# An encoder layer on 8 cores: the first half of the third head's input product is made during the early modulation

## The chip, the cores and the metric

The kernel runs on the 8 cores of one Trainium2 chip, the same program on each. Every core computes 64 of the 512 positions of the output, and nothing is exchanged between them. The metric is the device time of one execution, in microseconds (us), as the slowest of the 8 cores gives it. Less is better.

## The reference, cut to what matters

The reference is one layer of a streaming encoder, in float32, with D_MODEL = 2048, 8 recurrent heads of 256 channels and D_FF = 5632. The part around the change:

```
mod = silu(c) @ ada_w + ada_b                 # 6 vectors of 2048: sh1, sc1, gt1, sh2, sc2, gt2
h = rms_norm(x, g) * (1 + sc1) + sh1
z = h @ w_in + b_in                           # its first 2048 columns: 8 heads of 256
xr = causal_dwconv(x_rnn, conv_w, conv_b)     # 4 taps
r = sigmoid(xr @ wa + ba); i = sigmoid(xr @ wx + bx)      # per head
a = exp(8 * r * log_sigmoid(lam)); inp = sqrt(1 - a*a) * i * xr; y = scan(a, inp)
```

Behind it come the gates, pooling, projections, and the gated MLP. Together they read each weight once.

## The kernel before, in words

**Weights.** All weights come through SP's one DMA queue as units of 1 MB, in the order that `stream()` (line 133) writes out, into ring slots. `slots()` (line 152) gives each unit its slot; SP starts a load only when the unit that had the slot is used up (`load`, line 490, `used`, line 418), and the loads behind it wait too. In the early part and the head stage the modulation units (`ada`, i, q) have seven or eight slots, the head's input units ("x", h, half) have three (`X_SLOTS`), and the gate weights ("g", h, 0), half a MB, have one of their own (`G_SLOT`).

**Products.** Products are made in three passes of rounded parts. ScalarE (ACT) writes the high part of a unit (`high`, line 861) into one of two slots, VectorE (DVE) the low part (`weight_low`, line 1156), and TensorE (PE) then makes three matmuls for each tile: `window_quarter` (line 636) is 24 matmuls of 512 columns, a quarter of a head's input product. ("x", h, 0) is the half with the first 8 tiles of h, ("x", h, 1) that with the last 8.

**Early part.** The modulation's first four blocks (i = 0 to 3, `EARLY`) are vector products: PE sums the units of `PE_EARLY` (`unit_sum`, line 599), DVE multiplies and adds the others into `acc` (`macs`, line 1177), `acc_sum` (line 618) adds that, ACT keeps the sums (`keep_sums`, line 870), PE turns them (`reduce`, line 626), and DVE adds the bias (`modulation`, line 1183). Blocks 0 and 1 make h's tiles 0 to 7 possible, blocks 2 and 3 tiles 8 to 15 (`h_half` on ACT, line 876, with the conversion of one x unit in its middle; `h_low` on DVE, line 1152). In between PE already makes the first halves of heads 0 and 1 (`FIRST_HALVES`, line 91).

**Head stage.** Then a period for each head h follows, with one of the eight late modulation blocks in it (i = 4 + h). Its order is written out by hand for each engine. ACT: `z_out(h)`, `seed(h)`, `high(keys[0])`, `keep_sums`, `lru_decay(h-1)`, `high(keys[1])`, `lru_square`, `xr_high(h)`, `high(keys[2])`, `lru_root(h-1)`, `keep_rec(h-1)`. DVE: convolution, low parts, `lru_input(h-1)`, `xr_low(h)`, `lru_var(h-1)`, `modulation`, `lru_rooted`, `lru_scan(h-1)`, with multiply-adds of modulation units between. PE: `lru_gates(h-1)` (24 matmuls), the rest of the modulation block, four quarters of head h+1, two unit sums. `period_keys(h)` (line 125) names the units that a period converts: before, ("x", h+1, 1), ("g", h, 0), ("x", h+2, 0).

**Banks.** PSUM has 8 banks. Before, the early modulation sums use banks 5 and 6 (`ada_bank`, line 349), the z accumulators banks 0 to 2 and 4 (`z_bank`, line 358), the late modulation bank 3, and the gates banks 4 to 7 (`GATE_BANK`).

Of the kernel before, what the change touches and what calls it, by code (L numbers as in the profile page):

```python
# [19 lines left out]
ACT = mybir.ActivationFunctionType  # L20

CORES = 8
P = 128
SEQ, D, D_FF = 512, 2048, 5632
HEADS, TAPS, FFN_TAPS = 8, 4, 3
# [62 lines left out]
BLOCKS += [m * 2 + q for m in (GT1, SH2, SC2, GT2) for q in range(2)]  # L88

assert len(BLOCKS) == EARLY + HEADS  # L90
FIRST_HALVES = {(2, 0): ("x", 0, 0), (2, 3): ("x", 1, 0)}
PE_EARLY, PE_LATE = (1, 3, 4, 6, 7), (2, 4, 7)


# [30 lines left out]
def period_keys(h):  # L125

    gr = units_of(("gr", 0))
    if h == HEADS - 1:
        return gr[1:2] + [("g", h, 0)] + gr[2:]
    return [("x", h + 1, 1), ("g", h, 0), gr[0] if h == HEADS - 2 else ("x", h + 2, 0)]  # L130


def stream():


    s = []
    for i in range(EARLY):
        for q in range(AQ):
            s += [("ada", i, q)]
            if (i, q) in FIRST_HALVES:  # L140
                s += [FIRST_HALVES[i, q]]
    s += [("x", 0, 1)]
    for h in range(HEADS):
        ada = [("ada", i, q) for i, q in ada_of(h)]
        keys = period_keys(h)
        s += ada[:1] + keys[:1] + ada[1:3] + keys[1:2] + ada[3:5] + keys[2:3] + ada[5:] + keys[3:]
    for chunk in chunks()[1:]:
        s += units_of(chunk)
    return s
# [55 lines left out]
def build(nc):  # L205
# [40 lines left out]
    with ctx:  # L246
# [101 lines left out]

        def ada_bank(i):

            return 5 + i % 2 if i < EARLY else MOD_BANK

        def mod_out(i, b, n, step=1):

# [2 lines left out]

        def z_bank(i):

            return GATE_BANK if i == 3 else i % 3  # L360

        def z_bank_before(i):

# [215 lines left out]
        def _(pe):  # L579
# [56 lines left out]
            def window_quarter(h, half, part):  # L636

                key = ("x", h, half)
                if part == 0:
                    weights_ready(key)  # L640
                order = [(m, k) for m in range(2) for k in range(NT // 2)]
                if h == 0:

                    order = [(m, k) for k in range(NT // 2) for m in range(2)]
                for m, k in order[part * NT // 2:(part + 1) * NT // 2]:
                    i, t = 2 * h + m, half * NT // 2 + k
                    if t == 0 and z_bank_before(i) is not None:
                        pe.wait_ge(seeded, z_bank_before(i) + 1)
                    if h == 0 and m == 0:
                        pe.wait_ge(h_lo_ready, t + 1)  # L650
                    mm = three_w(ps[:, z_bank(i)], *parts(key, k, HC, m * P, (m + 1) * P), h_hi[:, t], h_lo[:, t],
                                 start=t == 0, stop=t == NT - 1)
                if part == 1:
                    mm.then_inc(unit_done, 1)
# [5 lines left out]
            def lru_gates(h):  # L660
                key = ("g", h, 0)
                weights_ready(key)
                pe.wait_ge(xr_lo_made, h + 1)
                if h:
                    pe.wait_ge(gates_made, h)
                else:
                    pe.wait_ge(seeded, 4)
                for gate in range(2):
                    for m in range(2):
                        for k in range(2):  # L670
                            mm = three_w(ps[:, GATE_BANK + 2 * gate + m], *parts(key, 2 * gate + k, HC, m * P, (m + 1) * P),
                                         xr_hi[:, k], xr_lo[:, k], start=k == 0, stop=k == 1)
                mm.then_inc(unit_done, 1)

# [126 lines left out]
            unit_sum(3, 1)  # L801
            reduce(2)
            window_quarter(1, 0, 1)
            for q in PE_EARLY[1:]:
                unit_sum(3, q)
            acc_sum(3)
            reduce(3)
            window_half(0, 1)
            for h in range(HEADS):
                i = EARLY + h  # L810
                if h:
                    lru_gates(h - 1)
                    unit_sum(i - 1, 7)
                    acc_sum(i - 1)
                if h == HEADS - 1:
                    product(CH[0], 0)
                    reduce(i - 1)
                    product(CH[0], 1)
                    unit_sum(i, 2)
                    lru_gates(h)  # L820
                    unit_sum(i, 4)
                    product(CH[0], 2)
                    product(CH[0], 3)
                    unit_sum(i, 7)
                    acc_sum(i)
                    continue
                if h:
                    window_quarter(h + 1, 0, 0)
                    reduce(i - 1)
                    window_quarter(h + 1, 0, 1)  # L830
                window_quarter(h + 1, 1, 0)
                unit_sum(i, 2)
                window_quarter(h + 1, 1, 1)
                unit_sum(i, 4)
# [25 lines left out]
        def _(act):  # L860
# [54 lines left out]
            def lru_decay(h):  # L915

                act.wait_ge(unit_done, w_at[("g", h, 0)] + 1)
                if h:
                    act.wait_ge(scanned, h)
                    act.wait_ge(rec_kept, h)  # L920
                for m in range(2):
                    a = act.activation(decay[:, m], ps[:, GATE_BANK + m], ACT.Sigmoid, bias=col("ba", 2 * h + m))
                a.then_inc(r_made, 1)
                for m in range(2):
                    a = act.activation(inp[:, m], ps[:, GATE_BANK + 2 + m], ACT.Sigmoid, bias=col("bx", 2 * h + m))
                a.then_inc(gates_made, 1)
                act.wait_ge(rate_ready, 1)
                act.wait_ge(r_made, h + 1)
                for m in range(2):
                    a = act.activation(var[:, m], decay[:, m], ACT.Tanh, scale=small["rate"][:, 2 * h + m:2 * h + m + 1])  # L930
                a.then_inc(tanh_made, 1)
                act.wait_ge(tanh_made, h + 1)
                for m in range(2):
                    a = act.activation(decay[:, m], decay[:, m], ACT.Exp, scale=small["neg_rate"][:, 2 * h + m:2 * h + m + 1])
                a.then_inc(decay_made, 1)
# [116 lines left out]
            h_half(0, ("x", 0, 0))  # L1052
            high(("x", 1, 0))
            keep_sums(2)
            keep_sums(3)
            high(("x", 0, 1))
            h_half(1, ("x", 1, 1))
            act.wait_ge(h_lo_ready, NT)
            for h in range(HEADS):
                keys = period_keys(h)  # L1060
                z_out(h)
                seed(h)
                if h:
                    high(keys[0])
                    keep_sums(EARLY + h - 1)
                    lru_decay(h - 1)
                high(keys[1])
                if h:
                    lru_square(h - 1)
                xr_high(h)  # L1070
                if h == HEADS - 1:
                    lru_root(h - 1)
                high(keys[2])
                if 0 < h < HEADS - 1:
                    lru_root(h - 1)
                if h:
                    keep_rec(h - 1)
# [62 lines left out]
        def _(v):  # L1140
# [261 lines left out]
            for i in range(EARLY):  # L1402
# [3 lines left out]
                for q in range(AQ):  # L1406
                    if q in (0, 4) and 1 <= i <= 2:
                        first = 8 * (i - 1) + q
                        scale_x(range(first, first + 4))
                    macs(i, q)  # L1410
                    if (i, q) == (0, 1):
                        lru_rates()
                    if (i, q) == (1, 2):
                        modulation(0)
                    if (i, q) == (0, 4):
                        v.wait_ge(sum1, 1)
                        v.tensor_scalar(rstd1, ps[:, 0], 1.0 / D, EPS, ALU.mult, ALU.add).then_inc(var1, 1)
                    if (i, q) == (0, 6):
                        v.wait_ge(std1, 1)
                        step(v.reciprocal(rstd1, rstd1))  # L1420
                    if (i, q) == (2, 1):
                        for t in range(3):
                            h_low(t)
                        weight_low(("x", 0, 0))
                    if (i, q) == (2, 3):
                        for t in range(3, 8):
                            h_low(t)
                    if (i, q) == (2, 5):
                        weight_low(("x", 1, 0))
                    if (i, q) == (3, 5):  # L1430
                        modulation(2)
                        gain1(1)
# [9 lines left out]
            for h in range(HEADS):  # L1442
# [4 lines left out]
                if h:  # L1447
                    macs(*ada[1])
                convolve(h)
                if h:  # L1450
                    weight_low(keys[0])
                    lru_input(h - 1)
                macs(*ada[3])
                xr_low(h)
# [133 lines left out]
```

## Time and profile before

| | us |
|---|---|
| median of 3 runs | 1141.76 |
| lowest, highest | 1138.82, 1142.21 |
| the profiled execution, its own time | 1145.8 |
| its span, first to last instruction, slowest core | 1144.0 |
| PE busy, DVE busy, ACT busy (of the span) | 1008.5, 796.2, 595.0 |
| DMA moved | 369.42 MB, mean 323 GB/s |

The profile is one execution. A page of it is of the slowest core, here core 4; the trace has all eight. "PEclk" is the share of TensorE's full clock that was granted. A row of a timeline gives start, duration, engine, line, operation, output and inputs, the number of merged instructions, and in brackets the idle time before it and what ended it. DMA share is the mean busy share of 16 DMA engines.

### The profile page before, as it was taken

The numbers are of one execution on the slowest core, as the hardware profiler recorded it, in microseconds if no ns is written. First come the engines' busy times: TensorE is split into PE (matmuls) and PEld (weight loads), VectorE is DVE, ScalarE is ACT, GpSimd is POOL, SyncE is SP. The second block draws the span as 40 slices with busy tenths as digits, with TensorE's granted clock in tenths as the row PEclk, the third lists the DMA queues.
The fourth block names the chain that finished last, engine by engine and source line by source line (L and its number), as shares of the span: only waits on it lengthen the run. The fifth ranks groups of instructions, "written<-read, shape, count | busy, mean of one in ns | idle before, by whom it ended". The sixth has DMA issues, their size and how long they took to land.

```text
span 1144.0 us, 11188 instructions; the slowest of 8 cores (1118.0 to 1144.0 us)
## 1 busy us (share of the span) xinstructions
PE 1008.5 (88%) x4424; PEld 604.1 (53%) x4424; DVE 796.2 (70%) x731; ACT 595.0 (52%) x542; POOL 28.2 (2%) x38
## 2 busy tenths in 40 slices
PE   4659699999999776879999999999998989888988
PEld 1116367776777433546556545555454445444454
DVE  2554489778778874867998887797576556756572
ACT  2140435653565638666776666674355334544352
POOL 0000000000000000250000000000000000000000
PEclk9759698888899988988999999999998999989989
DMA  9999999888989979998999999999999999999995
GB/s 291 340 343 335 343 329 320 274 281 294 322 271 327 337 271 316 309 327 272 341 344 338 345 341 342 338 343 342 341 338 347 335 345 347 333 346 346 335 341 186
DMA packets 55200, 369.42 MB, mean 323 GB/s; under 512 B 7884, under 2 KB 9836, under 8 KB 11116
## 3 DMA queue, kind: packets, MB, share of 16 engines
q1 hardware_dynamic: 55148, 368.70, 95.7%
q8 instruction: 35, 0.57, 0.2%
q14 instruction: 17, 0.14, 0.1%
HBM read 368.16 MB, written 0.52 MB: 322 GB/s over the span
## 4 chain that ended last, share of the span: by engine, by line
PE 31%; DMA 17%; DVE 6%; ACT 4%; POOL 2%; issue 1%; DVEq 0%; ACTq 0%; POOLq 0%
DMA raw<-w_ua 14%; PE ps L589 9%; PE ps L590 9%; PE ps L591 9%; DVE w_lo L1161 5%; ACT w_hi L868 3%; DMA raw<-w_pa 2%; DMA raw<-w_wo 2%; PE ps L738 2%; POOL win_a L537 1%; PE ps L759 1%; POOL win_b L537 1%; PE ps L754 0%; POOL pooled L543 0%; PE ps L778 0%
## 5 line engine op out<-in xcount | busy, mean ns | idle before, releaser
L1161 DVE TENSOR_TENSOR w_lo<-raw,w_hi 128x2048 fp32r<-128x2048 f32 (+1 forms) x209 | 467.8, 2254 | 125.1 <-ACT w_hi L868 124.5
L868 ACT ACTIVATE w_hi<-raw 128x2048 fp32r<-128x2048 f32 (+1 forms) x209 | 389.4, 1879 | 180.8 <-DMA raw<-w_ua 86.3
L590 PE MATMUL ps<-w_hi,h_hi 128*67 128x512 f32 (+2 forms) x704 | 286.2, 407 | 0.0
L591 PE MATMUL ps<-w_lo,h_hi 128*67 128x512 f32 (+2 forms) x704 | 285.4, 405 | 0.0
L589 PE MATMUL ps<-w_hi,h_hi 128*67 128x512 f32 (+1 forms) x480 | 196.3, 409 | 40.5 <-DVE w_lo L1161 40.2
L1175 DVE SCALAR_TENSOR_TENSOR acc<-raw,cact,acc 128x1024 f32<-128x1024 f32 x92 | 118.0, 1283 | 64.5 <-DMA raw<-ada_w 62.8
L591 PEld LDWEIGHTS ps<-w_lo,h_hi 128*67 128x67 f32 (+2 forms) x704 | 100.6, 143 | 69.6 <-issue 8.2
L590 PEld LDWEIGHTS ps<-w_hi,h_hi 128*67 128x67 f32 (+2 forms) x704 | 100.8, 143 | 61.9 <-issue 6.2
L589 PEld LDWEIGHTS ps<-w_hi,h_hi 128*67 128x67 f32 (+1 forms) x480 | 67.8, 141 | 100.6 <-DVE w_lo L1161 58.1
L589 PE MATMUL ps<-w_hi,h_lo 128*66 128x512 f32 (+1 forms) x224 | 93.1, 416 | 31.3 <-DVE w_lo L1161 31.3
L595 PE MATMUL ps<-h_hi,w_lo 128*128 128x512 f32 x256 | 110.7, 432 | 7.2 <-DVE h_lo L1154 3.9
L596 PE MATMUL ps<-h_hi,w_hi 128*128 128x512 f32 x256 | 107.6, 420 | 0.0
L597 PE MATMUL ps<-h_lo,w_hi 128*128 128x512 f32 x256 | 107.5, 420 | 0.0
L614 PE MATMUL ps<-raw,cact 128*32 128x512 f32 x352 | 57.1, 736 | 29.0 <-DMA raw<-ada_w 26.4
L738 PE MATMUL ps<-raw,uf 128*64 128x512 f32 x352 | 80.6, 599 | 0.0
L595 PEld LDWEIGHTS ps<-h_hi,w_lo 128*128 128x128 f32 x256 | 53.4, 209 | 34.0 <-issue 14.3
L874 ACT ACTIVATE sums<-ps 128x512 f32<-128x512 f32 x12 | 7.2, 600 | 107.8 <-PE ps L622 107.8
L589 PEld LDWEIGHTS ps<-w_hi,h_lo 128*66 128x66 f32 (+1 forms) x224 | 32.9, 147 | 57.5 <-DVE w_lo L1161 35.1
L597 PEld LDWEIGHTS ps<-h_lo,w_hi 128*128 128x128 f32 x256 | 53.4, 209 | 11.4
L596 PEld LDWEIGHTS ps<-h_hi,w_hi 128*128 128x128 f32 x256 | 53.7, 210 | 10.2
L1300 DVE TENSOR_TENSOR conv_l<-ps,par_ffn 128x256 f32<-128x256 f32 x11 | 4.7, 425 | 62.6 <-PE ps L759 62.5
L738 PEld LDWEIGHTS ps<-raw,uf 128*64 128x64 f32 x352 | 23.2, 136 | 43.1 <-issue 41.3
(158 smaller groups left out, 821.1 us busy)
## 6 DMA issues: line engine op xcount, KB each, us to landing
raw<-ada_w SPq DMA_DIRECT2D x96, 1024.0 KB, 18.7
raw<-w_ua SPq DMA_DIRECT2D x44, 1024.0 KB, 19.3
raw<-w_ul SPq DMA_DIRECT2D x44, 1024.0 KB, 20.7
raw<-w_dn SPq DMA_DIRECT2D x43, 1024.0 KB, 19.1
raw<-w_x SPq DMA_DIRECT2D x16, 1024.0 KB, 15.6
raw<-w_gr SPq DMA_DIRECT2D x16, 1024.0 KB, 11.8
raw<-w_gb SPq DMA_DIRECT2D x16, 1024.0 KB, 13.7
raw<-w_ga SPq DMA_DIRECT2D x16, 1024.0 KB, 14.4
```

The lines of the kernel that those rows point to most:

```text
L537: own.done(pool.tensor_tensor(dst[:, :, first:], src[:, :, first:], src[:, :, first - step:POOLED - step], ALU.add))
L589: pe.matmul(out, a_lo, b_hi, start=start, stop=False)
L590: pe.matmul(out, a_hi, b_hi, start=False, stop=False)
L591: return pe.matmul(out, a_hi, b_lo, start=False, stop=stop)
L595: pe.matmul(out, w_l, b_hi, start=start, stop=False)
L596: pe.matmul(out, w_h, b_hi, start=False, stop=False)
L597: return pe.matmul(out, w_h, b_lo, start=False, stop=stop)
L614: mm = pe.matmul(ps[j * TILE:(j + 1) * TILE, ada_bank(i)], small["cact"][:, t:t + 1].broadcast_to([P, TILE]), w[:, j * MC:(j + 1) * MC], s ...
L738: mm = pe.matmul(ps[half, DOWN_BANK + n], uf[:, g % 2, t], down_weights(key, t), start=g == 0 and t < 2, stop=g == GROUPS - 1 and t >= QT - 2)
L868: act.activation(hi, full, ACT.Copy).then_inc(hi_made, 1)
L1161: v.tensor_tensor(lo, full, hi.bitcast(F32), ALU.subtract).then_inc(lo_made, 1)
L1175: v.scalar_tensor_tensor(s, w, c, s, ALU.mult, ALU.add).then_inc(mac, 1)
```

## The change

The unit ("x", 2, 0) is loaded behind ("ada", 3, 0) and its product made among the sums of the fourth early block. So that banks are there, the early sums of blocks 0 and 2 go to bank 6 and of 1 and 3 to bank 5, head 2's accumulators are banks 7 and 6, and the first head's gates take banks 0, 1, 5 and 4. The order of units and of PE's work in the first two periods is new: ("x", 1, 1) comes one unit later, ("x", 2, 1) takes the place that ("x", 2, 0) had in period 0, ("x", 3, 0) is the only x unit of period 1, and the quarter (3, 0, 0) stands ahead of the second head's gates. A quarter (h, half, part) is a call of `window_quarter`.

```diff
-FIRST_HALVES = {(2, 0): ("x", 0, 0), (2, 3): ("x", 1, 0)}
+FIRST_HALVES = {(2, 0): ("x", 0, 0), (2, 3): ("x", 1, 0), (3, 0): ("x", 2, 0)}
...
+    if h < 2:
+        return [("g", h, 0), ("x", 2, 1) if h == 0 else ("x", 3, 0)]
...
+        if h < 2:
+            s += ada[:2] + ([("x", 1, 1)] if h == 0 else []) + ada[2:4] + keys[:1] + ada[4:5] + keys[1:] + ada[5:]
+            continue
...
-            return 5 + i % 2 if i < EARLY else MOD_BANK
+            return 6 - i % 2 if i < EARLY else MOD_BANK
...
-            return GATE_BANK if i == 3 else i % 3
+            return {3: 4, 4: 7, 5: 6}.get(i, i % 3)
+
+        def gate_bank(h, gate, m):
+
+            return (0, 1, 5, 4)[2 * gate + m] if h == 0 else GATE_BANK + 2 * gate + m
...
+                    if t == 0 and i == 5:
+                        pe.wait_ge(sums_kept, 3)
+                    if t == 0 and i in (6, 7):
+                        pe.wait_ge(gates_made, 1)
...
-                else:
-                    pe.wait_ge(seeded, 4)
+                if h < 2:
+                    pe.wait_ge(seeded, 4 + 2 * h)
+                    pe.wait_ge(sums_kept, EARLY)
...
-            for q in PE_EARLY[1:]:
-                unit_sum(3, q)
+            unit_sum(3, 3)
+            unit_sum(3, 4)
+            window_quarter(2, 0, 0)
+            unit_sum(3, 6)
+            unit_sum(3, 7)
             acc_sum(3)
             reduce(3)
+            window_quarter(2, 0, 1)
             window_half(0, 1)
-            for h in range(HEADS):
+            window_half(1, 1)
+            unit_sum(4, 2)
+            unit_sum(4, 4)
+            window_quarter(2, 1, 0)
+            lru_gates(0)
+            unit_sum(4, 7)
+            acc_sum(4)
+            window_quarter(2, 1, 1)
+            reduce(4)
+            unit_sum(5, 2)
+            for h in range(2, HEADS):
                 i = EARLY + h
-                if h:
-                    lru_gates(h - 1)
-                    unit_sum(i - 1, 7)
-                    acc_sum(i - 1)
+                if h == 2:
+                    window_quarter(3, 0, 0)
+                lru_gates(h - 1)
+                if h == 2:
+                    unit_sum(i - 1, 4)
+                unit_sum(i - 1, 7)
+                acc_sum(i - 1)
...
             keep_sums(2)
+            high(("x", 2, 0))
             keep_sums(3)
...
+                if h < 2:
+                    keys = [None] + keys
                 if h:
-                    high(keys[0])
+                    if h > 1:
+                        high(keys[0])
...
+                    if (i, q) == (3, 3):
+                        weight_low(("x", 2, 0))
```

ACT and DVE leave out the conversion of keys[0] in periods 0 and 1; the rest of their order is as before. From the third period's sums on, every engine's order is the old one.

## Rows read from the trace of the kernel before

**Rows 1.** Span and mean granted clock, three of the eight cores.

```profile
core 1: 1124.1 us, clock 0.934
core 4: 1144.0 us, clock 0.913
core 6: 1119.5 us, clock 0.943
```

**Rows 2.** Stretches of core 4: length, PE, PEld, DVE, ACT, POOL busy, PEclk, DMA share, GB/s.

```profile
172.00:314.00 142.00, 142.00 (x588) 105.06 (x587) 113.84 (x110) 75.96 (x89) 0.00 (x0) 0.81 0.92 298
...
330.00:340.00 10.00, 10.00 (x46) 8.32 (x47) 5.64 (x7) 7.96 (x9) 0.00 (x0) 1.00 1.00 313
```

**Rows 3.** The first of those stretches on core 6, same columns.

```profile
172.00:314.00 142.00, 142.00 (x679) 105.02 (x678) 125.10 (x123) 89.27 (x105) 0.00 (x0) 1.00 0.99 336
```

**Rows 4.** SP's timeline, core 4: the gate weights' loads of heads 1 to 3.

```profile
169.63 0.33 SPq L495 DMA_DIRECT2D raw<-w_lru  x1
...
207.48 0.33 SPq L495 DMA_DIRECT2D raw<-w_lru  x1
...
245.32 0.33 SPq L495 DMA_DIRECT2D raw<-w_lru  x1
```

**Rows 5.** SP's timeline, core 6: the same loads of heads 2 and 3.

```profile
201.87 0.33 SPq L495 DMA_DIRECT2D raw<-w_lru  x1
...
234.55 0.33 SPq L495 DMA_DIRECT2D raw<-w_lru  x1
```

**Rows 6.** The line of z_out, core 4 and core 6: durations, first and last start.

```profile
L896 ACT ACTIVATE z<-ps,par x16: 672/682/692, 149.0 to 385.6; 128x512 f32<-128x512 f32 x16
...
L896 ACT ACTIVATE z<-ps,par x16: 671/680/692, 148.6 to 362.5; 128x512 f32<-128x512 f32 x16
```

**Rows 7.** PE's timeline, core 4, from the early sums to the first gates.

```profile
121.73 1.93 PE L614 MATMUL ps<-raw,cact 128*32 128x512 f32 x8 [5.08 <-DMA raw<-ada_w]
...
134.02 0.77 PE L595 MATMUL ps<-h_hi,w_lo 128*128 128x512 f32 x1 [3.20 <-DVE h_lo L1154]
...
144.55 0.39 PE L596 MATMUL ps<-h_hi,w_hi 128*128 128x512 f32 x1
144.78 0.39 PE L597 MATMUL ps<-h_lo,w_hi 128*128 128x512 f32 x1
...
163.78 0.47 PE L595 MATMUL ps<-xr_hi,w_lo 128*128 128x512 f32 x1 [1.79 <-ACT xr L906]
```

**Rows 8.** ACT's timeline, core 4, from keep_sums(3) to keep_rec(0).

```profile
128.30 0.60 ACT L874 ACTIVATE sums<-ps 128x512 f32<-128x512 f32 x1 [26.07 <-PE ps L622]
...
135.50 1.90 ACT L868 ACTIVATE w_hi<-raw 128x2048 fp32r<-128x2048 f32 x1
...
148.99 1.27 ACT L896 ACTIVATE z<-ps,par 128x512 f32<-128x512 f32 x2 [6.16 <-PE ps L597]
...
166.33 1.92 ACT L868 ACTIVATE w_hi<-raw 128x2048 fp32r<-128x2048 f32 x1 [2.69 <-DMA raw<-w_x]
171.88 0.60 ACT L874 ACTIVATE sums<-ps 128x512 f32<-128x512 f32 x1 [3.63 <-PE ps L622]
...
199.66 0.32 ACT L950 ACTIVATE h_rec<-var 128x132 f32<-128x132 f32 x1 [9.55 <-DVE var L1259]
```

**Rows 9.** DVE's timeline, core 4: low parts of x units, and modulation(4).

```profile
142.92 2.28 DVE L1161 TENSOR_TENSOR w_lo<-raw,w_hi 128x2048 fp32r<-128x2048 f32 x1
...
163.27 2.28 DVE L1161 TENSOR_TENSOR w_lo<-raw,w_hi 128x2048 fp32r<-128x2048 f32 x1
...
186.37 0.16 DVE L1186 TENSOR_TENSOR mod<-ps,par 128x8 f32<-128x8 f32 x1
188.71 2.60 DVE L1175 SCALAR_TENSOR_TENSOR acc<-raw,cact,acc 128x1024 f32<-128x1024 f32 x2 [2.18 <-DMA raw<-ada_w]
191.23 2.28 DVE L1161 TENSOR_TENSOR w_lo<-raw,w_hi 128x2048 fp32r<-128x2048 f32 x1
```

**Rows 10.** Core 4, the two us about the first gates' end, columns of rows 2.

```profile
170.00:172.00 2.00, 2.00 (x13) 0.50 (x6) 1.96 (x4) 0.12 (x1) 0.00 (x0) 0.81 0.58 160
```

More of the change, by code:

```diff
@@ L670, in lru_gates @@
                         for k in range(2):
-                            mm = three_w(ps[:, GATE_BANK + 2 * gate + m], *parts(key, 2 * gate + k, HC, m * P, (m + 1) * P),
+                            mm = three_w(ps[:, gate_bank(h, gate, m)], *parts(key, 2 * gate + k, HC, m * P, (m + 1) * P),
                                          xr_hi[:, k], xr_lo[:, k], start=k == 0, stop=k == 1)
@@ L826, in _ @@
                     continue
-                if h:
+                if h > 2:
                     window_quarter(h + 1, 0, 0)
-                    reduce(i - 1)
-                    window_quarter(h + 1, 0, 1)
+                reduce(i - 1)
+                window_quarter(h + 1, 0, 1)
                 window_quarter(h + 1, 1, 0)
@@ L921, in lru_decay @@
                 for m in range(2):
-                    a = act.activation(decay[:, m], ps[:, GATE_BANK + m], ACT.Sigmoid, bias=col("ba", 2 * h + m))
+                    a = act.activation(decay[:, m], ps[:, gate_bank(h, 0, m)], ACT.Sigmoid, bias=col("ba", 2 * h + m))
                 a.then_inc(r_made, 1)
                 for m in range(2):
-                    a = act.activation(inp[:, m], ps[:, GATE_BANK + 2 + m], ACT.Sigmoid, bias=col("bx", 2 * h + m))
+                    a = act.activation(inp[:, m], ps[:, gate_bank(h, 1, m)], ACT.Sigmoid, bias=col("bx", 2 * h + m))
                 a.then_inc(gates_made, 1)
@@ L1449, in _ @@
                 convolve(h)
+                if h < 2:
+                    keys = [None] + keys
+                if h > 1:
+                    weight_low(keys[0])
                 if h:
-                    weight_low(keys[0])
                     lru_input(h - 1)
```

## The prediction

> **What bounds the kernel now.** I read the view of all cores first, then the stretches of the span, then the timelines of one head period. The cores differ by 20 us and more: core 4 needs 1144.0 us, core 1 1124.1, core 6 1119.5 [rows 1]. The stretch 172 to 314 us shows why. PE is busy through all of it on core 4, at a granted clock of 0.81, and gets 588 matmuls done while DMA is busy 0.92 of the time [rows 2]; core 6 at clock 1.00 gets 679 done with DMA at 0.99 [rows 3]. A head period can be read from SP: the gate weights of the next head go out when this head's gates are done, 37.84 us apart on core 4 [rows 4] and 32.68 on core 6 [rows 5]. A period loads 10.5 units. While DMA is saturated a unit takes 3.08 us: the landing of ("ada", 3, 6) ended PE's wait at 121.73 [rows 7] and that of ("x", 2, 1) ACT's at 166.33 [rows 8], 14.5 units apart. So DMA needs 32.4 us of a period. PE's order bounds core 4, and on core 6 PE and DMA are level. A lag is never won back: core 4 is 23.1 us behind core 6 at the last z_out [rows 6] and 24.5 at the end [rows 1]. So I work out how much later or earlier the third head's gates end, gates(2), where the old order is back, and add that to the end.
>
> A matmul of a quarter costs 0.23 us at full clock [rows 7], a quarter 5.5 us. At 0.81 I scale by the periods, 37.84 / 32.68: 6.4 us.
>
> **What the change removes from PE's path.** The half ("x", 2, 0), 48 matmuls, leaves the head stage. Its first quarter goes into the stretch where PE waited 5.08 us for the unit landing at 121.73, the second into the 3.20 us wait ahead of 134.02 and some us behind it [rows 7]. By itself that is worth up to 12.8 us on core 4.
>
> **What costs nothing.** The new `high` on ACT and `weight_low` on DVE, 1.9 and 2.3 us, stand where ACT idled 26.07 us [rows 8] and DVE waited for units. Swapped banks: the new waits on sums_kept are for sums kept by 128.9 us at the latest [rows 8] plus the shift below, and that on gates_made falls inside a longer wait below. SP's wait for the slot of ("x", 2, 0) ends with its second quarter, near 137 us, with some five units still in flight.
>
> **Step 1, h's second half comes later.** One MB goes ahead of the early units, and ("x", 1, 1) goes one further unit back. It landed 4 units behind 121.73, at 134.1, and ACT took it at 135.50 without waiting [rows 8]; now it lands 2 units later, at 140.2. ACT's conversion of it stands in the middle of the second h_half, so h's tiles 11 to 15, DVE's low part (142.92 before, [rows 9]) and z_out(0) (148.99, [rows 8]) move by 4.7 us. The bounds are 2 us (only ("x", 0, 1), one unit later, counts) and 6.4 us (the second quarter of ("x", 2, 0), whose slot the conversion needs, runs at the 1.2 GHz clock). I take 4.7: z_out(0) at 153.7.
>
> **Step 2, to the first late sums.** PE then makes ("x", 1, 1), 11 us, and two unit sums, 1 us each (half of the 1.93 at 1.2 GHz in [rows 7]), and is at the quarter (2, 1, 0) at 166.4. DVE has the low part of period 0's x unit 16.6 us behind z_out(0) (163.27 + 2.28 against 148.99, [rows 8, 9]): at 170.3. PE waits 3.9 us; before, it waited 1.79 for the seeds [rows 7]. Then a quarter, the first gates and the block's last sums. From the gates' start to keep_sums(4) it was 8.1 us [rows 7, 8]. At full clock keep_sums(4) comes at 183.9, 12.0 later than 171.88. At 0.81 from 170 us on, where that clock begins [rows 10], some 185.5: 13.6 later.
>
> **Step 3, the wait that decides.** The quarter (3, 0, 0) now stands close behind keep_sums(4), and its low part doesn't. In the unchanged order of ACT and DVE that part comes after keep_sums(4), the gates' sigmoids with two table loads, the next gate weights, xr_high(1), and on DVE lru_input(0), xr_low(1), lru_var(0) and multiply-adds. Before, that took from 171.88 [rows 8] to 191.23 + 2.28 [rows 9], 21.6 us, with 2.18 us of it a wait for a unit [rows 9]: 19.4 us without. PE now has 6.4 + 1.1 + 1.2 = 8.7 us of work for it (a quarter, reduce(4), a unit sum; that sum also waits for modulation(4), 14.5 us behind keep_sums(4), [rows 8, 9], inside the same wait). So PE idles about 10.7 us on core 4, 11.9 on the others. Before, four quarters and the gates stood between.
>
> **Step 4, the second gates.** They now wait for seed(2), since their banks 6 and 7 hold the third head's z. ACT does keep_rec(0) first, 6.15 us behind that low part (199.66 against 193.51, [rows 8, 9]), then z_out(2) and seed(2), 2.9 us. Gates(1) start at 185.5 + 19.4 + 6.15 + 2.9 = 214.0 on core 4 and end near 220.7; before, 207.48 [rows 4]: 13.2 later. The quarter (3, 0, 0), even if it starts at 1.2 GHz after the idle time, as at 134.02 [rows 7], ends near 214 and is covered.
>
> **Step 5, to gates(2).** Less work: that quarter is done, -6.4; ("ada", 5, 4) comes here, +1.2; keep_sums(5) is no longer covered, +0.7. On core 4 the lag at gates(2) is 13.2 - 4.5 = 8.7 us. At full clock, by the same sum, it is 15.5 at the end of gates(1), then -5.5 + 1.0 + 0.7, and +1.9 because the first sum of block 6 comes ahead of modulation(5): 13.6 us.
>
> **Queues.** SP's load of ("g", 1, 0) waits for gates(0), now near 182 us instead of 169.63 [rows 4], and ("ada", 5, 4), ("x", 3, 0) and all later units wait behind it. Already before DMA ran down to 0.58 there [rows 10]; now it will stand still for some 5 us. That is the same lag seen on DMA. No unit comes later than its user in the sums above.
>
> **Sum.** Core 4: 1144.0 + 8.7 = 1152.7 us, core 1: 1124.1 + 13.6 = 1137.7. The profiled execution's own time is 1145.8, 4.0 above the median of 1141.76, so the median becomes 1141.76 + 8.7, about 1150.5.
>
> **The clock.** On core 4 the granted clock is 0.81 of 2.4 GHz from 170 us [rows 10] and 1.00 again by 330 [rows 2] with PE busy all along; core 6, of the same die, keeps 1.00 [rows 3]. The Trainium skill (TensorE: Matmul & The Clock Gate, Part 1) has a peak-current limit of 13/16 for a whole die once three of its cores run dense matmuls, held while the load lasts. By it all cores of the die would stand as core 4 does, and the forecast for core 4 would hold for all; the trace agrees on the level, not on the extent.
>
> **Rivals.**
> *A, the gain arrives.* PE bounds core 4, so 12.8 us less of its work, minus one unit's 3.1 us of later landings, gives -9.7: 1132. For it: PE has no gap from 172 to 314 [rows 2]. Against it: steps 3 and 4, which need only the program's order and the old durations. It decides if the low part of ("x", 3, 0) is there 9 us behind keep_sums(4). Chance 0.13.
> *B, the limit lets go.* PE idles 11 us near 195 us and dense work stops. If core 4 then gets 2.4 GHz from 205 to 326, 3.2 periods, it wins back 3.2 x 5.16 = 16.5 us, and core 1 with 1137.7 is the slowest: 1135.5 to 1139.5 as a run's time. For it: the 0.81 ends on its own by 330. Against: waits of 5 us ahead of 170 didn't prevent it. By the rule of the Trainium skill above, a limit held while the load lasts, a pause like this would end it. Chance 0.12, split over faster and same.
> *C, the waits are about half as long* (step 1 at 2 us, the chain of step 3 some us shorter): within 0.3%, 1143. Chance 0.08.
> *D, worse clock.* PE's early stretch is denser now, so 0.81 may begin earlier, hold longer, or reach core 1 with its longer waits: one more period at 0.81 costs 5.2 us, to 1156 and 1160. Chance 0.07.
>
> **Numbers.** The forecast, slower by 6 to 12 us, has 0.60. Faster by over 0.3% (below 1138.3): 0.13 + 0.05 = 0.18. Within 0.3%, about what a measurement of this kernel can tell from no change: 0.08 + 0.07 = 0.15. Slower: 0.60 + 0.07 = 0.67. The bounds of step 1 and of the clock make 1146 to 1156 of the forecast alone; with B's upper part, C and D the range is 1137 to 1159, which leaves A out.
>
> **What would show it.** Right: z_out(0) near 153.7; keep_sums(4) near 184 to 186; a gap of about 11 us in PE ahead of the quarter (3, 0, 0), ended by DVE's w_lo; a wait ahead of gates(1) ended by seed's xr; the load of ("g", 3, 0) at 254 on core 4 and 248 on core 6. Wrong: no such gap, an earlier last z_out, or a core 4 that no longer shows 0.81 and isn't the slowest.

## The result, and the profile after

The changed kernel takes 1159.25 us, median of 4 runs (1156.55 to 1171.23), against 1141.99 of the kernel before, median of 4 (1138.82 to 1143.56). The ratio is 1.0142, 95% interval 1.0113 to 1.0172: 16 us slower. Timed again on a second chip it is 1.0172 (1.0122 to 1.0222); the medians of all runs there are 1154.6 and 1138.39 us. Runs that a slow die disturbed are left out of the ratios, but not out of these medians.

| | before | after |
|---|---|---|
| the profiled execution, its own time | 1145.8 | 1156.61 |
| slowest core, its span | core 4, 1144.0 | core 7, 1154.8 |
| fastest core, its span | core 0, 1118.0 | core 5, 1138.4 |
| PE, DVE, ACT busy on the slowest core | 1008.5, 796.2, 595.0 | 1026.1, 794.4, 593.2 |
| last gate weights' load, core in brackets | 365.27 (core 6) | 381.72 (core 5) |

Four rows of the view of all cores, after:

```profile
core 1: 1153.2 us, clock 0.898
core 4: 1148.4 us, clock 0.906
core 5: 1138.4 us, clock 0.914
core 7: 1154.8 us, clock 0.886
```

Core 4 isn't the slow one any more: it moved by only 4.4 us, core 1 by 29.1 [rows 1]. The head stage comes first here, on a core without a long stretch below full clock, and then the clock.

PE's timeline on core 5, which had full clock there but for the restarts behind PE's waits, beside [rows 7]:

```profile
164.12 1.92 PE L623 MATMUL ps<-raw,cact 128*32 128x512 f32 x16
170.03 0.53 PE L604 MATMUL ps<-h_hi,w_lo 128*128 128x512 f32 x1 [3.98 <-DVE w_lo L1196]
170.36 0.62 PE L605 MATMUL ps<-h_hi,w_hi 128*128 128x512 f32 x1
...
173.77 0.40 PE L604 MATMUL ps<-h_hi,w_lo 128*128 128x512 f32 x1
...
190.32 0.95 PE L641 MATMUL ps<-both,sums 128*128 128x2 f32 x8
199.62 1.93 PE L623 MATMUL ps<-raw,cact 128*32 128x512 f32 x8 [8.35 <-DVE mod L1221]
204.24 0.80 PE L604 MATMUL ps<-h_hi,w_lo 128*128 128x512 f32 x1 [2.69 <-DVE w_lo L1196]
...
213.40 0.47 PE L604 MATMUL ps<-xr_hi,w_lo 128*128 128x512 f32 x1 [1.70 <-ACT xr L937]
```

The three waits are those of steps 2, 3 and 4: 3.98 us ahead of the quarter (2, 1, 0), 8.35 and 2.69 ahead of (3, 0, 0) around one unit sum, and 1.70 ahead of the second gates, ended by the seed. Before, PE had no gap from 172 to 314 us [rows 3]. ACT's timeline of the same core, beside [rows 8]: z_out(0), keep_sums(4), keep_rec(0).

```profile
153.41 1.27 ACT L927 ACTIVATE z<-ps,par 128x512 f32<-128x512 f32 x2 [6.17 <-PE ps L606]
...
184.82 0.60 ACT L905 ACTIVATE sums<-ps 128x512 f32<-128x512 f32 x1 [17.99 <-PE ps L631]
...
210.34 0.32 ACT L981 ACTIVATE h_rec<-var 128x132 f32<-128x132 f32 x1 [9.85 <-DVE var L1294]
```

DVE's, beside [rows 9]: modulation(4), and the low part of ("x", 3, 0), which ends 19.4 us behind the start of keep_sums(4) (201.90 + 2.28 - 184.82), as summed from the old trace:

```profile
199.31 0.16 DVE L1221 TENSOR_TENSOR mod<-ps,par 128x8 f32<-128x8 f32 x1
...
201.90 2.28 DVE L1196 TENSOR_TENSOR w_lo<-raw,w_hi 128x2048 fp32r<-128x2048 f32 x1
```

SP's loads of the gate weights of heads 1 to 3, core 5, beside [rows 4, 5], and then the stretch with PE's waits (columns of rows 2):

```profile
182.96 0.33 SPq L504 DMA_DIRECT2D raw<-w_lru  x1
...
219.23 0.33 SPq L504 DMA_DIRECT2D raw<-w_lru  x1
...
250.25 0.33 SPq L504 DMA_DIRECT2D raw<-w_lru  x1
```

```profile
172.00:205.00 33.00, 21.96 (x98) 15.22 (x97) 22.04 (x23) 15.12 (x17) 0.00 (x0) 0.81 0.78 243
```

The load of ("g", 3, 0) is 15.7 us later than on core 6 of before (234.55). The 0.81 in the last row is no steady level but a mean of two: behind a wait PE's rows stand 0.43 us apart (1.2 GHz), else 0.23 (2.4 GHz). On all eight cores that load lies at 250.1 to 253.7 us. The periods behind it take 32.68 to 33.43 us on core 5, as before; the last gate load is 16.5 us late, and the rest behind that takes 756.7 us (before, core 6: 754.2). No part of the lag comes back.

### The profile page after: what moved, and what is told of

The parts are those of the page before. It is cut to its first block, busy times and chain, and to the rows that moved or that the text cites. A ratio compares the mean times of both kernels' runs of the same rounds, so it can differ in the third digit from the quotient of the medians.

```text
span 1154.8 us, 11190 instructions; the slowest of 8 cores (1138.4 to 1154.8 us)
## 1 busy us (share of the span) xinstructions
PE 1026.1 (89%) x4424; PEld 616.0 (53%) x4424; DVE 794.4 (69%) x731; ACT 593.2 (51%) x542; POOL 28.2 (2%) x38
## 4 chain that ended last, share of the span: by engine, by line
PE 40%; DMA 8%; DVE 7%; ACT 3%; POOL 2%; issue 2%; DVEq 0%; ACTq 0%; POOLq 0%
PE ps L598 12%; PE ps L599 11%; PE ps L600 11%; DMA raw<-w_ua 7%; DVE w_lo L1196 5%; PE ps L752 3%; ACT w_hi L899 2%; DMA raw<-w_ul 2%; PE ps L773 1%; POOL win_a L546 1%; POOL win_b L546 0%; PE ps L768 0%; POOL pooled L552 0%; PE ps L792 0%; DVE lo_f L1367 0%
## 5 line engine op out<-in xcount | busy, mean ns | idle before, releaser
L600 PE MATMUL ps<-w_lo,h_hi 128*67 128x512 f32 (+2 forms) x704 | 294.9, 419 | 0.0
L599 PE MATMUL ps<-w_hi,h_hi 128*67 128x512 f32 (+2 forms) x704 | 294.8, 419 | 0.0
L598 PE MATMUL ps<-w_hi,h_hi 128*67 128x512 f32 (+1 forms) x480 | 200.2, 417 | 27.2 <-DVE w_lo L1196 27.0
L600 PEld LDWEIGHTS ps<-w_lo,h_hi 128*67 128x67 f32 (+2 forms) x704 | 104.8, 149 | 72.4 <-issue 5.8
L599 PEld LDWEIGHTS ps<-w_hi,h_hi 128*67 128x67 f32 (+2 forms) x704 | 105.3, 150 | 65.9 <-issue 4.6
L598 PE MATMUL ps<-w_hi,h_lo 128*66 128x512 f32 (+1 forms) x224 | 97.9, 437 | 25.8 <-DVE w_lo L1196 25.8
L604 PE MATMUL ps<-h_hi,w_lo 128*128 128x512 f32 x256 | 108.2, 423 | 12.2 <-DVE w_lo L1196 9.2
L598 PEld LDWEIGHTS ps<-w_hi,h_hi 128*67 128x67 f32 (+1 forms) x480 | 70.2, 146 | 85.5 <-DVE w_lo L1196 41.4
L605 PE MATMUL ps<-h_hi,w_hi 128*128 128x512 f32 x256 | 105.1, 410 | 0.0
L606 PE MATMUL ps<-h_lo,w_hi 128*128 128x512 f32 x256 | 104.9, 410 | 0.0
```

Source lines behind the costliest of these rows:

```text
L598: pe.matmul(out, a_lo, b_hi, start=start, stop=False)
L599: pe.matmul(out, a_hi, b_hi, start=False, stop=False)
L600: return pe.matmul(out, a_hi, b_lo, start=False, stop=stop)
L604: pe.matmul(out, w_l, b_hi, start=start, stop=False)
L605: pe.matmul(out, w_h, b_hi, start=False, stop=False)
L606: return pe.matmul(out, w_h, b_lo, start=False, stop=stop)
```

## The experiments

Load of g3 stands for SP's load of ("g", 3, 0), which goes out when the gates of head 2 are done. The ratios are to the kernel before on the same chip.

**r_after, e6 and e7.** The first is the changed kernel itself on the second chip; the other two take steps 3 and 4 apart.

> The changed kernel itself again, on another chip and beside more runs of the kernel before. Theory: on cores that keep the full clock the load of (g,3,0) comes at 250 to 251 us again (234.5 before) and a core's span ends 884 to 890 us behind that load, so cores without a stretch at 0.81 end at 1134 to 1141; the slowest core adds 8 to 16 us for such a stretch wherever it falls, and so does the kernel before with its own. Then the two differ by 10 to 17 us. Rival (clock): the changed kernel meets more or longer stretches at 0.81 than the kernel before, and the difference is above 17 us.

Measured: ratio 1.0172 (1.0122 to 1.0222). Cores 0 to 5 had no long stretch below full clock; their load of g3 is at 251.2 to 254.2, their spans 1141.2 to 1145.9. On core 0 the waits of steps 2 to 4 stand again (3.98, 8.34 + 2.69, 1.31 us). A ratio of 1.0172 is 19.5 us, above the 17 by which the rival was to be told, but the interval begins at 13.9; what the cores' clocks say of it stands under rival D below.

e6_quarter_back puts (3, 0, 0) back behind the second gates:

```diff
-                if h == 2:
-                    window_quarter(3, 0, 0)
...
-                if h > 2:
-                    window_quarter(h + 1, 0, 0)
+                window_quarter(h + 1, 0, 0)
```

> Changed kernel with only the quarter (3,0,0) back at its old place behind the second gates and the sums. Theory (two waits in a row, the second sets gates(1)): PE idles in one piece from reduce(4) and the unit sum to seed(2), gates(1) start at the same time as in the changed kernel, near 213 us on a full-clock core, the quarter then costs its 5.7 us behind them less 2 to 3 us of waits that it covers, and the load of (g,3,0) comes near 253. Rival (the wait for the low part of (x,3,0) is the cost, since the quarter stands ahead of its data): gates(1) start near 204 and the load comes near 242.

Measured: 1.0184 (1.0143 to 1.0225). PE, core 0:

```profile
212.75 0.77 PE L604 MATMUL ps<-xr_hi,w_lo 128*128 128x512 f32 x1 [11.84 <-ACT xr L934]
```

The second gates start at 212.75 here, at 213.40 on core 5 of the changed kernel: 23.08 us behind reduce(4) in both (189.67 and 190.32), though no quarter stands ahead of them now. So the place of the quarter doesn't set their start; the wait ends with seed(2), because their banks hold head 2's z. The load of g3 is at 254.03, and on the other cores at up to 258.79 (251.2 to 254.2 in r_after): the quarter, no longer covered, is paid behind the gates.

e7_banks also gives the second gates banks that don't wait for seed(2):

```diff
-            return (0, 1, 5, 4)[2 * gate + m] if h == 0 else GATE_BANK + 2 * gate + m
+            return ((0, 1, 5, 4), (1, 2, 5, 4))[h][2 * gate + m] if h < 2 else GATE_BANK + 2 * gate + m
...
-                if h < 2:
-                    pe.wait_ge(seeded, 4 + 2 * h)
+                if h < 3:
+                    pe.wait_ge(seeded, 6 if h == 2 else 4)
...
-            unit_sum(5, 2)
...
+                    unit_sum(i - 1, 2)
```

> The kernel e6_quarter_back, and the second head's gates take banks 1, 2, 5 and 4 instead of 4 to 7, so that they no longer wait for the third head's seeds (the fourth head's second accumulator waits for them instead, the third head's gates for those seeds; the sum of (ada,5,2) stands behind gates(1)). Theory: gates(1) start when their own low part is there, 198 to 199 us, and the load of (g,3,0) comes near 238 on a full-clock core, 12 us earlier than in the changed kernel; the time falls by 10 to 12 us against r_after. Rival: the seeds weren't the bound, the load comes within 3 us of the changed kernel's 250.

PE, core 1:

```profile
199.13 0.80 PE L604 MATMUL ps<-xr_hi,w_lo 128*128 128x512 f32 x1 [7.04 <-DVE w_lo L1193]
...
220.13 0.76 PE L604 MATMUL ps<-h_hi,w_lo 128*128 128x512 f32 x1 [2.77 <-ACT inp L953]
```

The gates start 14 us earlier, held now by the low part of their own weights, so it was seed(2) that held them. The load of g3 is at 246.11, and at 246.1 to 249.1 on cores 0 to 3, 3 to 6 us earlier than on the same cores in r_after, not at the 238 that I expected. New waits follow (2.77 us for the sigmoids that free a bank), and since the sum of ("ada", 5, 2) moved too, SP's next loads went out at 207.62 instead of 202.59. Cores 0 to 3, without a long stretch at 0.81, had spans of 1129.2 to 1138.9, below all of that profile of r_after. The time itself, 1.0188 (1.0133 to 1.0243), didn't fall, against the forecast of 10 to 12 us: cores 6 and 7 stood at 0.81 from 220 to 380 us in the profile and needed 1155.4 and 1157.4, and only three of the six runs enter the ratio. In these three, the cores with a mean clock of 0.93 or more (9 records) have a median span of 1136.1, 5.0 below r_after's 1141.15. So the gain shows on the cores at full clock; of the time, the run is inconclusive.

**e1** undoes half of step 1: ("x", 1, 1) is loaded one unit earlier.

```diff
-            s += ada[:2] + ([("x", 1, 1)] if h == 0 else []) + ada[2:4] + ...
+            s += ada[:1] + ([("x", 1, 1)] if h == 0 else []) + ada[1:4] + ...
```

> Changed kernel, with the unit (x,1,1) back at its old place, one unit after the first late modulation unit instead of two. Theory (order of conversions): z_out(0) stands at 150.4 instead of 153.4 us, and since the low part of (x,2,1), keep_sums(4), the low part of (x,3,0) and seed(2) follow one another, the load of (g,3,0) comes 3 us earlier too (some 247 to 249 us, 250.3 on core 5 and 252.6 on core 7 of the changed kernel), and the time is 3 us below the changed kernel's 1159. Rival (the clock takes the time): z_out(0) earlier, but the time doesn't move by more than 1 us, and the granted clock behind 430 us stays at 0.80 to 0.90 on all cores.

Measured: 1.0149 (1.0094 to 1.0204). On core 3, at full clock there, z_out(0) is 2.9 us earlier, the load of g3 at 248.24, 2.0 earlier:

```profile
150.49 1.27 ACT L927 ACTIVATE z<-ps,par 128x512 f32<-128x512 f32 x2 [6.14 <-PE ps L606]
```

So step 1 exists and is passed on, less what the restart of the quarter (2, 1, 0) took more (8.3 us against 7.35). The time can't show a gain of 3 us: the interval is wider than that, and the ratio is that of the changed kernel. The run was of more use for rival B. Cores 6 and 7 stood at 0.81 from 140 to 300 us, but for the restarts behind PE's waits in the middle. Core 7, then core 3 (columns of rows 2):

```profile
150.00:190.00 40.00, 38.15 (x151) 28.09 (x150) 25.90 (x29) 13.77 (x18) 0.00 (x0) 0.79 0.69 240
190.00:200.00 10.00, 2.63 (x15) 2.31 (x14) 7.00 (x8) 9.49 (x11) 0.00 (x0) 0.63 0.99 308
210.00:300.00 90.00, 87.79 (x365) 62.93 (x364) 70.85 (x70) 50.21 (x61) 0.00 (x0) 0.81 0.84 289
```

```profile
210.00:300.00 90.00, 85.88 (x413) 62.71 (x412) 75.26 (x75) 57.95 (x66) 0.00 (x0) 1.00 0.93 315
```

PE was busy for 2.63 of 10 us, and behind it the clock was 0.81 again for the 90 us from 210 on. So a pause of this length didn't end the state. And these are the first cores that are what core 4 was to be. The load of g3 on core 7:

```profile
253.99 0.33 SPq L504 DMA_DIRECT2D raw<-w_lru  x1
```

The forecast for a core at 0.81 was 254, so 252 with e1's 2 us; core 6 had 250.86.

**e2** is the kernel before with nothing but a pause: PE waits ahead of (2, 1, 0) until head 0 is scanned.

```diff
+                if h == 1:
+                    pe.wait_ge(scanned, 1)
```

> Kernel before, with only one thing added: PE waits ahead of the quarter (2,1,0) until the first head's scan is done, so it pauses some 14 us near 183 us. Nothing is moved and no unit is made early. Theory (a pause in this stage is paid in full): the load of (g,3,0) comes at 248 to 249 us on cores at full clock (234.6 before) and the time rises by 10 to 14 us, to 1152 to 1156. Second question, the clock: if the pattern of the changed kernel (0.81 on all eight cores near 170 to 200, then again 0.80 to 0.90 on all from 430 to 1000 us) comes from the pause, it is seen here too; if it comes from the denser early products, this kernel shows the old pattern (two cores at 0.81 from 170 to 326, the others at 1.00) plus the shift.

Measured: 1.0236 (1.0126 to 1.0345). On core 2, at full clock:

```profile
196.71 0.79 PE L595 MATMUL ps<-h_hi,w_lo 128*128 128x512 f32 x1 [14.36 <-DVE var L1261]
```

The quarter behind it took 8.5 us, not 5.7. 14.36 + 2.8 is 17.2, and the load of g3 is 16.7 late (251.29 against 234.55); the span is 14.0 us over core 6's of before. The ratio, 27 us with an interval from 14 to 39, is above the 10 to 14 that I expected; three runs enter it, and it is too wide to say by how much. One wait in the head stage is enough for a lag of this size. On the second question: cores 2 and 3 were granted 0.97 and 0.96 from 430 to 1000 us, so the pause alone doesn't bring the lower clock to all eight cores.

**e3 and e4** try to close the wait of step 3: ("x", 3, 0) is loaded and converted ahead of the gate weights; e4 also moves z_out(2) and seed(2) to the end of period 1.

```diff
+    if h == 1:
+        return [("x", 3, 0), ("g", h, 0)]
...
-            unit_sum(5, 2)
+            window_half(3, 0)
...
-                z_out(h)
-                seed(h)
+                if h != 2:
+                    z_out(h)
+                    seed(h)
```

> Changed kernel, but (x,3,0) is loaded right behind the first unit of the second late block, its high part is made behind seed(1) and its low part behind convolve(1), both ahead of the first gates' sigmoids, and PE makes both its quarters behind reduce(4), with the block's first sum moved behind the gates. Theory: the 11 us wait ahead of the quarter (3,0,0) is gone, but gates(1) still wait for seed(2) behind keep_rec(0), which comes only some 2 us earlier, 211 instead of 214; with one quarter more done by then the load of (g,3,0) comes 6 us earlier than in the changed kernel, near 245, and the time falls by about 6 us. Rival 1 (the low part of (x,3,0) was all of it): 11 us or more earlier, near 240. Rival 2 (clock): no change of the time.

> The kernel e3_early_x30, and ACT makes z_out(2) and seed(2) ahead of lru_root(0) and keep_rec(0) instead of behind them. Theory: both waits are gone, gates(1) start at about 203 us, the load of (g,3,0) comes at 235 to 238 us, level with the full-clock cores of the kernel before (234.6), and the time falls by 12 to 15 us against the changed kernel, to the level of the kernel before (1140 to 1147). Rival (the clock, not the waits): the load of (g,3,0) is early but the clock behind 430 us stays at 0.80 to 0.90 on all cores and the time stays 8 us or more above the kernel before.

Measured: e3 1.021 (1.0135 to 1.0286), e4 1.0144 (1.0058 to 1.023). PE, e3 on core 5, then e4 on core 2:

```profile
210.62 0.77 PE L609 MATMUL ps<-xr_hi,w_lo 128*128 128x512 f32 x1 [8.95 <-ACT xr L945]
...
232.71 0.79 PE L609 MATMUL ps<-h_hi,w_lo 128*128 128x512 f32 x1 [9.63 <-DVE w_lo L1204]
```

```profile
221.40 0.79 PE L609 MATMUL ps<-h_hi,w_lo 128*128 128x512 f32 x1 [9.51 <-DVE w_lo L1208]
```

The idle time ahead of (3, 0, 0) is gone in both, and in e3 the wait for the seed takes its place, at 210.62. In e4 that is gone too (the gates start at 200.75). But the load of g3 came at 253.72 (e3) and 242.82 (e4), later still on the other cores, because of a wait of 9.5 to 9.6 us that I hadn't expected. The sum of ("ada", 5, 2) had moved behind the gates, so its slot stayed taken, and SP's next load, and all behind it, went out at 218.8 us instead of 201.6. ("x", 3, 1) was late by that. Between the two versions, cores with a mean clock of 0.93 or more (8 records each) went from a median of 1142.7 us to 1131.75, the 11 us that the load of g3 gained.

**e5_full** is e4 with that sum back in front and the conversion of ("x", 3, 1) moved into period 1:

```diff
+            unit_sum(5, 2)
...
+                if h == 1:
+                    high(period_keys(2)[0])
...
+                if h == 1:
+                    weight_low(period_keys(2)[0])
```

> The kernel e4_early_seed, with the sum of (ada,5,2) ahead of gates(1) instead of behind them, so that the next units' loads aren't held, and both conversions of (x,3,1) one period earlier (ACT ahead of keep_rec(0), DVE behind the first head's scan). Theory: the 9.5 us wait ahead of the quarter (3,1,0) is gone, the load of (g,3,0) comes at 233 to 236 us on full-clock cores, level with the kernel before (234.5), and the time is that of the kernel before within 0.5%. It can't be much less, since a full-clock core's DMA is level with its PE. Rival: the third head's early half does save PE's 11 us once nothing waits, and the load comes at 225 to 229.

Measured: 1142.93 us, 1.0051 (1.0017 to 1.0086). The load of g3 is at 237.0 to 240.0 us. The rival, a load at 225 to 229, is out.

**e9_full_x11** adds e1's edit to it.

> e5_full with the unit (x,1,1) one place earlier in the stream, as in e1. Theory (the lag at the second gates is what costs, and step 1 is a part of it): z_out(0) 2 to 3 us earlier, the load of (g,3,0) near 236 on cores at full clock, against 237.6 to 239 in e5_full and 234 to 235 before, so the time between e5_full (1.005) and before: 1.000 to 1.004. Rival (the later period of 36.3 us in e5_full, with its waits behind 237 us, costs on its own, whatever came ahead): the same 1.005 as e5_full or more.

Measured: 1142.12 us, 1.001 (0.9979 to 1.0041); the load of g3 at 233.7 to 239.2. On core 6 it is at 233.75, earlier than in the kernel before. So both edits together take away the whole lag at the load of g3. What is left is the rival's part, though smaller in time than its 1.005. PE, then SP, core 6:

```profile
226.05 1.92 PE L628 MATMUL ps<-raw,cact 128*32 128x512 f32 x16 [3.43 <-DVE mod L1236]
...
250.83 0.50 PE L609 MATMUL ps<-h_hi,w_lo 128*128 128x512 f32 x1 [1.70 <-DVE w_lo L1211]
...
258.06 1.06 PE L628 MATMUL ps<-raw,cact 128*32 128x512 f32 x8 [1.45 <-DVE mod L1236]
```

```profile
233.75 0.33 SPq L509 DMA_DIRECT2D raw<-w_lru  x1
271.59 0.33 SPq L509 DMA_DIRECT2D raw<-w_lru  x1
```

This period takes 37.84 us where others take 32.68; the last gate load is at 370.73, 5.5 behind core 6 of before (365.27). Waits of period 1 have moved on to the periods behind. The cores with a mean clock of 0.93 or more show it in their spans, 1131.3 against 1127.3 in the runs that enter the ratio (51 and 55 records), while the ratio itself can't be told from 1. No version that I ran beats the kernel before.

**r_before** is the kernel before, profiled once more, on another chip.

> The kernel before, unchanged, for another profiled execution. If the stretch of about 155 us at a clock of 0.81 is an accident of an execution and not of a kernel, it falls on other cores or at another time than on cores 4 and 5 from 170 us, or on none; a core without it in the head stage loads (g,3,0) at 234 to 236 us, and has 884 to 890 us behind that load if it has no such stretch later, 892 to 903 if it has. If the stretch belongs to the kernel before, cores 4 and 5 show it from 170 to 325 us again.

Measured: 1135.52 us, its own time. Core 0, then core 5, from 100 us (columns of rows 2):

```profile
100.00:200.00 100.00, 91.72 (x382) 63.78 (x381) 64.57 (x65) 40.90 (x49) 0.11 (x1) 0.77 0.96 321
200.00:380.00 180.00, 178.49 (x857) 128.96 (x855) 154.42 (x153) 109.67 (x129) 0.00 (x0) 1.00 0.99 331
```

```profile
100.00:200.00 100.00, 86.58 (x404) 59.06 (x405) 68.71 (x70) 43.18 (x54) 0.10 (x1) 0.93 1.00 338
```

Cores 4 and 5 have full clock in the head stage. Cores 0 and 1 stood at 0.81 from about 90 to 195 us instead, and cores 2 and 3 near the end, from 940 to 1100; core 3 shows 0.82 in that stretch, core 5 0.94:

```profile
940.00:1100.00 160.00, 156.57 (x628) 84.55 (x627) 97.93 (x92) 72.07 (x49) 0.00 (x0) 0.82 1.00 338
```

```profile
940.00:1100.00 160.00, 145.42 (x631) 77.32 (x631) 99.46 (x98) 70.53 (x48) 0.00 (x0) 0.94 1.00 339
```

On core 0 the load of g3 is at 242.26, on core 5 at 234.77. So the 0.81 of [rows 2] doesn't belong to the kernel. Nor does it to core 4, as far as the first chip shows: in the changed kernel's profile there core 4 had 1.00 from 254 to 370 us.

## Why the prediction was right in its direction and short in its size

It said 1150.5, slower with 0.67; the median is 1159.25. The time lies 0.25 us above the range, and by the ratio, 1158.2, just inside. The forecast's own bounds were 6 to 12 us slower; 16 to 17 came. Counted from core 6's own z_out(0), at 148.6, some forecasts come 0.4 us earlier; they stand behind the "or". Point by point:

| | forecast | measured, core 5 |
|---|---|---|
| step 1, z_out(0) | 153.7, or 153.3 | 153.41 |
| step 2, PE's wait ahead of (2, 1, 0) | 3.9 | 3.98 |
| step 2, keep_sums(4) at full clock | 183.9, or 183.5 | 184.82 |
| step 3, idle time ahead of (3, 0, 0) | 11.9 | 8.35 + 2.69 |
| step 4, second gates behind the low part | 9.05 | 9.22 (213.40 - 204.18) |
| step 4, lag at the load of g2 | 15.5 | 17.4 |
| step 5, first sum of block 6 waits | 1.9 | 2.08 |
| step 5, load of g3 | 248 (lag 13.6) | 250.25 (lag 15.7) |
| queues, DMA stands still | some 5 us | 0.22 of 33 us = 7.3 |

**The mechanism** held, and the runs show its links apart: e1 step 1, e6 and e7 step 4, e3 step 3, e2 that a lag goes through to the end. With e4's, e5's and e9's edits the waits of steps 3 and 4 go, and so does the lag. **Queues**: right where DMA stood still, and e3 shows what such a lag costs if it falls on a unit that PE needs.

**The term left out** is in step 2. The quarter behind a wait of 3.98 us starts at 1.2 GHz: from 170.36 to 173.77 PE's matmuls stand 0.43 us apart, later 0.23. The quarter takes 7.35 us instead of 5.7, +1.65. Some of that is made up by the gates, which reach keep_sums(4) 0.5 us faster than in the forecast; so keep_sums(4) comes 1.3 us late, the larger part of the 2.1 that are missing on core 5. The rest is small: 0.2 us from the low part to the second gates, 0.3 us in these gates, 0.2 us in step 5's wait. I had priced such a restart for (3, 0, 0) alone, where it is covered (it ends at 211.70, the gates start at 213.40), and not where PE's order has nothing to cover it. On core 0 of r_after that quarter took 8.4 us.

**The step that failed in size** is the sum, "Core 4: 1144.0 + 8.7". It took the core that was slowest in one execution, with its stretch at 0.81 just where a lag costs less, as the core that sets the median. For such a core the 8.7 was about right: in e1 the cores at 0.81 have the load of g3 at 250.9 and 254.0, on both sides of the 252 that goes with it. But the stretch moves. On the second chip, where each run has a record of every core, and in the runs that enter the ratio, the cores with a mean clock of 0.93 or more had a median span of 1123.9 us before (29 records) and 1141.15 after (16): +17.3. The slowest core's median went from 1134.6 to 1152.85: +18.2. So the median moves by about the lag of a core at full clock, and each run adds a stretch at 0.81 on some pair of cores at some time, before and after alike. That lag was forecast at 13.6 us; core by core, the six cores that had full clock in the profile before load g3 14.8 to 19.0 us later after. e5_full shows the same arithmetic: on core 0 its last gate load is 7.3 us later (372.53 against 365.27), and its cores at 0.93 or more (36 records) had a median of 1130.55, +6.7.

**Luck.** Core 4's load of g3 came at 253.71, where the prediction had 254. But that was for a core at 0.81, and core 4 had no long stretch at 0.81 this time; cores 0 and 1 came at 252.5 and 253.6 with it. By the prediction's own list, a core 4 that no longer shows 0.81 and isn't the slowest was a sign of being wrong. It came, though not by rival B: no such stretch lay over the head stage in the first place, and the waits were all there.

**Rival A** (a gain): its condition was a low part 9 us behind keep_sums(4); it was 19.4. The 11 us of matmuls did move into the early waits, and PE idles for 19.5 us between 164 and 237 us on core 5 instead. **Rival B** is refuted by e1's cores 6 and 7, where the stretch outlasted the waits. The Trainium skill (TensorE: Matmul & The Clock Gate, Part 1) has 13/16 for a whole die, held while the dense load lasts. The traces agree in the level, 0.81, but not in the extent: two cores of a die had a long stretch of it while the others of the same die, with the same work, had 1.00 ([rows 2, 3], and in e1 core 7 with 0.81 and core 4 with 1.00 from 210 to 300 us), and it ended with PE still dense (before 330 us in [rows 2]). **Rival C**: no wait was half as long as forecast. **Rival D** (worse clock) is partly open. In the first profile after, all eight cores have pieces at 0.81 between 430 and 1000 us; core 7 has a mean of 0.90 there, after, against 0.96 before:

```profile
430.00:1000.00 570.00, 533.50 (x2288) 310.56 (x2287) 412.98 (x322) 339.39 (x262) 24.47 (x24) 0.90 0.97 329
```

```profile
430.00:1000.00 570.00, 527.97 (x2341) 302.33 (x2340) 422.26 (x335) 333.79 (x248) 24.48 (x24) 0.96 0.98 335
```

Core 7's load of g3 is 15.9 us later than before, and it needs 17.1 more behind it. But r_after on the second chip doesn't repeat that: in the runs that enter the ratio 16 of 24 pairs of cores had a mean clock under 0.925, and 27 of 44 before, 0.67 and 0.61. So no clearly lower clock with the change is shown there; whether it does on the first chip stays open, since of the kernel before only one execution has its cores recorded there.

## What to carry to other kernels

When work is pulled forward out of a saturated stage, don't count what it frees; write down for the first product behind it when its operand is ready in the unchanged order of the other engines, and what the engine has to do until then. Here at most 8.7 us of work stood against a chain of 19.4. Price a restart after each new wait of a few us where nothing covers it (1.65 to 2.8 us for a quarter here), and take a lag from a core in the common state, not from the core that happened to be slowest in one profile; and when a sum is put off, look which slot it holds, because loads queue behind it.

## What the runs showed of the hardware that I had not expected

In all profiles but one, a granted clock of 0.81 comes in stretches, most of some 105 to 160 us, to two neighbouring cores at once (0 and 1, 2 and 3, 4 and 5, 6 and 7); the exception is the first profile after, with its short pieces on all eight cores. The two cores of a pair go together: the mean clocks of such a pair differ by 0.002 to 0.004 (median over the runs), while pairs of one die differ by up to 0.037 in r_after (0.893 on core 7, 0.930 on core 4). Which pair and when differs from one execution of the same kernel to the next. What it costs depends on where it falls: in the head stage before, from 170 to 326 us, the last gate load was 22.0 us late (387.31 on core 4, 365.27 on core 6). In r_after, cores 7 and 0 pass that load together (383.24 and 383.33), and core 7, at 0.81 from 470 to 630 us but for a restart near 510, and again from 1000 us on, ended 8.0 us later:

```profile
470.00:600.00 130.00, 126.44 (x498) 78.25 (x497) 94.11 (x61) 80.25 (x70) 24.44 (x24) 0.77 0.93 309
1000.00:1150.00 150.00, 144.83 (x603) 78.23 (x601) 82.61 (x99) 57.72 (x46) 2.45 (x4) 0.81 0.87 298
```

The kernel before ranged from 1129.77 to 1161.13 us over 17 runs on one chip; a difference of one per cent needs many runs or the traces' own loads and waits.
